# A transformer layer with gathered and dense experts: VectorE's selections in step, fewer drains, and a counter in place of a drain

### Which function is being tuned?

```python
q = (t @ peer_wq).reshape(ntok, PEER_HEADS, 2, PEER_HALF)          # 8 heads
s = jnp.einsum('thpd,hpnd->thpn', q, peer_subkeys)                 # 2 halves x 128 keys
s1, i1 = lax.top_k(s[:, :, 0], PEER_TOPK)                          # 16 of 128
s2, i2 = lax.top_k(s[:, :, 1], PEER_TOPK)
cand = (s1[..., :, None] + s2[..., None, :]).reshape(ntok, PEER_HEADS, 256)
cidx = (i1[..., :, None] * PEER_N_KEYS + i2[..., None, :]).reshape(ntok, PEER_HEADS, 256)
top, pos = lax.top_k(cand, PEER_TOPK)                              # 16 of 256
idx = jnp.take_along_axis(cidx, pos, axis=-1)
gate = jax.nn.softmax(top, axis=-1)
...
u = peer_u[ib]                                                     # 16 rows of 1024 per token and head
a = jax.nn.gelu(jnp.einsum('thkd,td->thk', u, tb), approximate=False)
vv = peer_v[ib]
return jnp.einsum('thk,thkd->td', gb * a, vv)
```

### What does the change do?

Three edits in VectorE's queue.

1. Stages q0 and q1 of a selection take both key halves in step. q0 finds the best 8 of each half and blanks them out, q1 the next 8 of each. The two instructions of a kind, one per half, don't depend on each other and have no drain between them. `s_scr`, which lets the next scores be loaded, is raised in q0, not in q1.
2. Drains at the end of stages, of `pair_up`, `keys_of` and `idx_of`, and behind each weigh are gone. Drains stand instead at the beginning: in `select_stage`, `dense_gates`, `weights` and `dense_weights`.
3. A weigh depends on the weigh before it through `yf`. With the drain gone it waits on the counter `s_vu` that the weigh before it raises. As it already waits for its v row, this is a separate wait in the queue ahead of it.

VectorE's queue before has 1051 drains and after 708; separate waits are 14 and 269.

```diff
@@ pair_up
                 nc.vector.tensor_scalar(ntop, top[:, 0:1], -1.0, None, ALU.mult).then_inc(ready, 1)
-                dve.drain()
@@ keys_of, idx_of
                 nc.vector.tensor_reduce(dst, pick, mybir.AxisListType.X, ALU.add)
-                dve.drain()
...
                 keys_of(keys)
+                dve.drain()
                 nc.vector.scalar_tensor_tensor(out=idx[:, n % 4, :], in0=keys[:, :, 0], scalar=float(NKEYS),
                                                in1=keys[:, :, 1], op0=ALU.mult, op1=ALU.add).then_inc(s_idx, 1)
-                dve.drain()
@@ select_stage
                 scores = sc_ring[:, j % 2]
+                dve.drain()
                 if q == 0:
...
-                    top16(scores[:, 0, :], best[:, 0, :], besti[:, 0, :], rest[:, 0, :])
+                    for p in range(2):
+                        nc.vector.max(best[:, p, 0:8], scores[:, p, :])
                     dve.drain()
+                    for p in range(2):
+                        nc.vector.max_index(besti[:, p, 0:8], best[:, p, 0:8], scores[:, p, :])
+                        last = nc.vector.match_replace(out=rest[:, p, :], in_to_replace=best[:, p, 0:8],
+                                                       in_values=scores[:, p, :], imm_value=LOWEST)
+                    last.then_inc(s_scr, 1)
                 elif q == 1:
-                    top16(scores[:, 1, :], best[:, 1, :], besti[:, 1, :], rest[:, 1, :]).then_inc(s_scr, 1)
+                    for p in range(2):
+                        nc.vector.max(best[:, p, 8:16], rest[:, p, :])
                     dve.drain()
+                    for p in range(2):
+                        nc.vector.max_index(besti[:, p, 8:16], best[:, p, 8:16], rest[:, p, :])
@@ weigh
                 y, coef = yf[:, n % 2, :], expof[:, n % 4, s:s + 1]
+                if n + s > 0:
+                    dve.wait_ge(s_vu, TOPK * n + s)
...
                     nc.vector.scalar_tensor_tensor(out=y, in0=v, scalar=coef, in1=y, op0=ALU.mult,
                                                    op1=ALU.add).then_inc(s_vu, 1)
-                dve.drain()
```

### What did one profiled run look like?

One profiled execution on the slowest core, in us unless ns is written; L12 is line 12 of the kernel. 1 busy time (PEld: TensorE's weight loads), 2 busy tenths in 40 slices (PEclk: granted clock), 3 DMA queues, 4 the chain that ended last, 5 costly groups with the idle time before them and its releaser, 6 DMA issues.

```text
span 1595.4 us, 16354 instructions
## 1 busy us (share of the span) xinstructions
PE 1387.8 (87%) x5099; PEld 910.3 (57%) x5099; DVE 1213.6 (76%) x2476; ACT 281.0 (18%) x618; POOL 664.0 (42%) x578
## 2 busy tenths in 40 slices
PE   2999999989999999999999457799999979999700
PEld 2374767564578888888888346644444334444300
DVE  4641455857989888888899899996767768676688
ACT  2313001011212121212111258820000000000001
POOL 1004201236744443344445630035556556656670
PEclk8999999999999999999999779999999989999955
DMA  9944112378899999999999950059999999999983
GB/s 342 410 172 169 43 40 92 106 273 307 280 362 365 362 360 357 360 353 373 372 403 382 352 183 1 1 219 409 398 410 407 409 407 404 404 408 409 358 304 121
DMA packets 138924, 474.12 MB, mean 297 GB/s; under 512 B 15019, under 2 KB 30933, under 8 KB 134741
## 3 DMA queue, kind: packets, MB, share of 16 engines
q0 software_dynamic: 75648, 274.24, 45.8%
q1 hardware_dynamic: 59334, 194.65, 31.8%
q10 hardware_dynamic: 3856, 4.19, 0.8%
HBM read 464.64 MB, written 8.39 MB: 296 GB/s over the span
## 4 chain that ended last, share of the span: by engine, by line
DVE 48%; DMA 20%; PE 18%; issue 8%; POOL 3%; DVEq 3%; ACT 0%; POOLq 0%; ACTq 0%
DMA rings<-in_peer_v,idx 18%; DVE yf L1086 13%; DVE rings L1065 11%; PE pa L1258 6%; DVE temps L1112 4%; POOL rings L501 3%; PE pb L1382 3%; DVE big L1123 2%; PE pb L1258 2%; DVE temps L974 2%; DVE temps L978 2%; DVE temps L972 2%; DVE temps L975 1%; DMA rings<-in_peer_u,idx 1%; DVE temps L1004 1%
## 5 line engine op out<-in xcount | busy, mean ns | idle before, releaser
L501 POOL DMA_INDIRECT rings<-in_peer_v,idx x256 | 306.8, 1198 | 518.2 <-DVE yf L1086 477.1
L1065 DVE CUSTOM_DVE_ANT_0 rings<-rings,h2f 128x1024 f32<-128x1024 f32 x256 | 322.4, 1263 | 97.5 <-DMA rings<-in_peer_u,idx 77.2
L501 POOL DMA_INDIRECT rings<-in_peer_u,idx x256 | 286.2, 1118 | 240.8 <-DVE idx L1012 100.0
L1086 DVE SCALAR_TENSOR_TENSOR yf<-rings,temps,yf 128x1024 f32<-128x1024 f32 x254 | 325.5, 1282 | 70.3 <-DMA rings<-in_peer_v,idx 67.8
L1551 PE MATMUL pa<-rings,big 128*128 128x512 f32 x256 | 123.8, 607 | 14.8 <-DMA rings<-in_peer_v 14.0
L1551 PE MATMUL pb<-rings,big 128*128 128x512 f32 x256 | 120.3, 592 | 0.0
L1551 PE MATMUL pb<-hT,big 128*128 128x512 f32 x256 | 120.3, 592 | 0.0
L1551 PE MATMUL pa<-hT,big 128*128 128x512 f32 x256 | 120.3, 592 | 0.0
L1258 PE MATMUL pa<-hT,big 128*128 128x256 f32 (+2 forms) x368 | 118.2, 479 | 0.0
L1523 PE MATMUL pc<-hT,rings 128*128 128x256 f32 x512 | 113.1, 379 | 0.0
L1523 PE MATMUL pb<-hT 128*128 128x256 f32 x512 | 113.1, 379 | 0.0
(11 more groups left out here) (219 smaller groups left out, 1637.6 us busy)
## 6 DMA issues: line engine op xcount, KB each, us to landing
rings<-in_peer_ut SPq DMA_DIRECT2D x64, 512.0 KB, 6.9
hT<-in_peer_ut SPq DMA_DIRECT2D x64, 512.0 KB, 6.7
rings<-in_peer_v SPq DMA_DIRECT2D x64, 512.0 KB, 6.8
hT<-in_peer_v SPq DMA_DIRECT2D x64, 512.0 KB, 6.8
big<-in_w_mod SPq DMA_DIRECT2D x24, 1024.0 KB, 10.1
big<-in_w_in SPq DMA_DIRECT2D x12, 1024.0 KB, 5.8
big<-in_wq_tiles SPq DMA_DIRECT2D x8, 1024.0 KB, 6.5
big<-in_w_out SPq DMA_DIRECT2D x1, 4096.0 KB, 16.5
```

Source lines behind the costliest of these rows:

```text
L501: pool.indirect_dma_start(ring, None, table[:, :], bass.IndirectOffsetOnAxis(ap=idx_col, axis=0)).then_inc(landed, 16)
L1065: nc.vector.tensor_tensor_reduce(out=u, in0=u, in1=h2f[:, n % 2, :], scale=1.0, scalar=0.0, op0=ALU.mult, op1=ALU.add, accum_out=dots[:, n ...
L1086: nc.vector.scalar_tensor_tensor(out=y, in0=v, scalar=coef, in1=y, op0=ALU.mult, op1=ALU.add).then_inc(s_vu, 1)
```

### How fast was the old version?

| | us |
|---|---|
| median of 3 runs | 1593.81 (1591.35 to 1596.53) |
| the profiled execution's own time | 1597.28 |
| its span | 1595.4 |
| TensorE busy | 1387.8 (87%) |
| VectorE busy | 1213.6 (76%) |
| GpSimd busy | 664.0 (42%) |
| ScalarE busy | 281.0 (18%) |

### What was predicted before the run?

VectorE bounds up to the dense weights, transfers behind them. Saving 32.2 us starts group 8 at 843.0; transfers let dense weights start at 904; 904 + 664.5 = 1568.5 span, 26.9 less than before, so 1567, range 1556 to 1581.

### Faster or slower?

| | before | after |
|---|---|---|
| median, us | 1595.17 (4 runs) | 1567.43 (4 runs, 1565.72 to 1569.97) |
| profiled execution, us | 1597.28 | 1569.97 |
| its span, us | 1595.4 | 1567.9 |
| VectorE busy, us | 1213.6 | 1188.2 |

What follows compares the result with a forecast made beforehand.

Steps and rivals of the forecast that it cites:

- A drain is worth 0.15 to 0.21 us: VectorE's instruction borders: each removed drain saves 0.15 to 0.21 us, from +0.09 with one to -0.08 without.
- the gaps are the engine's own: Rival, VectorE's borders: it empties itself between any instructions, so gaps stay and time is 1594; chance 0.05.
- 32.2 us up to group 8: VectorE before group 8: 31.5 from selections + 1.7 from plain rows - 1.0 for doubled drains, start 843.0 instead of 875.25.
- the first term: VectorE's selections before group 8: 22 x 1.43 us = 31.5 us, with 1.02 of each 1.43 from q0 and q1.
- A drain behind a drain: Between dense gates and from last gate to stage: second drain costs 0.07 us, 14 places, 1.0 us lost.
- The added wait costs nothing: Ahead of 254 multiply-adds: zero, covered by the 1.23 us dot; also zero for 19 back-to-back ones, ends -1 and +3.4 us.
- Group 8 is held by transfers: Group 8 beside the first stream: 12.1 rows at 4.13 us, then 3.9 at 3.09; dense weights start at 904.
- the squeeze: Group 8's gathers beside the stream: rows slow to 4.13 us each; landed data when it begins takes off 1 us.
- The list of what could be late: Before the dense weights: TensorE's transposes and ScalarE's copies, 2.1 us together, through at 895, not binding at 904.
- Behind the dense weights nothing is gained: From dense weights to the end: transfers bound it, so removed drains buy nothing and 664.5 us stays.
- Full gain: Rival, group 8: landed rows in the rings carry it, TensorE's 895 binds, 36 us less, 1558; chance 0.09.
- The starved stream: Rival, TensorE's blocks between 760 and 893: faster gathers starve the first stream, ending it at 935, time 1600; chance 0.06.

Runs made afterwards that it cites:

- in step alone: Kernel before with only q0 and q1 taking both key halves in step, all trailing drains kept: 1581.04 us, ratio 0.9908.
- counter alone: Kernel before with a counter wait replacing the drain behind each multiply-add, drains added ahead of stages and gates, halves not in step: 1592.99 us, ratio 0.9995.
- bundle: Changed kernel with ScalarE's work for group 7 put after block 116 of the first stream instead of 123: 1570.01 us, ratio 0.9848.
- bundle_half: Changed kernel with ScalarE's group 7 work after block 116 instead of 123, and blocks 96 to 127 of the first stream loading half their columns: 1561.38 us.
- half_stream: Changed kernel with blocks 96 to 127 of the first stream loading only half of their columns: 1564.83 us, ratio 0.9815.
- late_old: Changed kernel with groups 9 to 17 on the old queue (halves one after the other, old drains, no counter): 1565.62 us, ratio 0.9817.
- mix16: Changed kernel with the 16 rows of group 9 spread over the dense weights, one behind every 15 tokens: 1561.08 us, ratio 0.9801.

### Why was the prediction right, and where its steps were off?

**A drain is worth 0.15 to 0.21 us.** Right: -0.07 to -0.09 at the borders whose drain went. The rival by which the gaps are the engine's own has fallen with the result and with the half of it that one edit brought alone. The prediction read the section of the Trainium skill that it names ("VectorE: DVE Perf Modes", "The DRAIN you can't avoid") as a rule without exception. The same section of the Trainium skill says that a next instruction that is not held starts earlier. The -0.09 of the trace agrees with that. The drains removed here are instructions in the program's own queue, and their price is the one measured.

**32.2 us up to group 8.** Right in sum, in part by luck: 875.25 became 843.29, 32.0 us less. Group 3 starts here, before and after:

```profile
478.87 1.23 DVE L1065 CUSTOM_DVE_ANT_0 rings<-rings,h2f 128x1024 f32<-128x1024 f32 x1
```

```profile
474.99 1.23 DVE L1076 CUSTOM_DVE_ANT_0 rings<-rings,h2f 128x1024 f32<-128x1024 f32 x1
```

From there to group 8's first dot it was 396.4 us before, 382.1 in step alone and 368.3 after: 28.1 less, 14.3 of it by the order. For these 18 selections the prediction's prices give 18 x 1.43 + 1.7 - 1.0 = 26.4, and 10.8 for the order. So the first term was sized too small: by the median times from multiply-add to dot, q0 and q1 together took 4.02 us before, 3.31 in step and 2.90 after. The order saved 0.71 a selection for the 0.60 taken, and the two trailing drains 0.41 for 0.42; q2 and q3 saved 0.21 and 0.20, as forecast. Left out was the 0.02 us that a short instruction behind a drain is longer. A drain behind a drain was sized too large, 0.07 for 0.05. The rest of the 32.0 is group 2, 8.0 us shorter where 4 x 1.43 = 5.7 were forecast, and a later start of it, 388.6 us for 384.5. Neither is a saving to count on: in the counter's kernel group 2 was 5.0 us shorter, where its edit is worth nothing, and in the nine other executions with the changed queue up to there group 2 starts between 383.7 and 391.2. Errors of up to 4 us, of both signs, made the sum look better than its terms.

**The added wait costs nothing.** Right for the rows with a dot between (counter alone). For the back-to-back ones, VectorE's timeline of after, then of before:

```profile
1516.71 13.79 DVE L1100 SCALAR_TENSOR_TENSOR yf<-rings,temps,yf 128x1024 f32<-128x1024 f32 x10
```

```profile
1544.22 5.42 DVE L1086 SCALAR_TENSOR_TENSOR yf<-rings,temps,yf 128x1024 f32<-128x1024 f32 x4
```

Ten take 13.79 us, (13.79 - 1.28) / 9 = 1.39 apart; before, four take 5.42, 1.38 apart. The wait is 0.01 us dearer than the drain, as the 0.10 worked out from a hand-over and a sequencer step had it.

**Group 8 is held by transfers.** 904 forecast, 905.24 measured, and the reason holds (bundle, bundle_half), though not its parts. By the stream's end 13 rows were done, not 12.1: in the first nine VectorE waited only 3.4 us for rows, so the squeeze came later than assumed, and 6.8 of the 10.2 us lie behind 886. The rows behind the stream's end did not return to 3.09 us; the last dots start at 890.95, 894.90, 898.90 and 902.58. There the first blocks of the second stream, issued from 884 on, keep the transfers at their rate (columns as in rows 1):

```profile
895.00:900.00 5.00, 0.86 (x6) 0.62 (x6) 3.52 (x4) 3.90 (x12) 4.35 (x3) 0.87 1.03 410
900.00:905.00 5.00, 0.00 (x0) 0.00 (x0) 3.75 (x6) 0.00 (x0) 3.18 (x4) 0.50 1.02 403
```

The two errors largely cancel. One bound was missed on the way: ScalarE's place in the stream. The list of what could be late named TensorE's transposes and ScalarE's copies but not the exponentials that the gates of row 8 wait for; they come at 879.8, after block 123, and VectorE met them 1.7 us early. It cost nothing only because the rows would have come late anyway. With transfers to spare it becomes a bound: in half_stream VectorE waits 5.8 us for it.

**Behind the dense weights nothing is gained.** Right: 662.7 us against 664.5, and late_old is no slower.

**The rivals.** Full gain did not come, since the rings' landed rows do not carry group 8; with a lighter stream and ScalarE's work earlier it nearly did (446 of 445). The starved stream did not come: TensorE took 442.2 us for the first stream before and after (450.60 to 892.8, 452.32 to 894.5), with transfers of 403 GB/s beside it in 800:850 of after.

### What carries over to other kernels?

Price a drain at the border: the distance between one instruction's end and the next one's start, with a drain and without, in the same trace; times the number of drains on the stretch in which the engine is the bound, and on no other. Then look for what stands a few microseconds behind it (a ring's supply, another engine's work placed by a table), because a saving of 32 us left 26 here, and the next bound was two at once. A row moved out of a transfer-bound stage gives back its bytes at the rate of the stretch that disappears, not at the rate that the row had beside others; the runs with 8 and with 16 rows moved bear this out to within some 3 us.

### What did the runs show of the hardware?

- A short instruction behind a drain is itself about 0.02 us longer (MATCH_VALUE_LOAD 0.092 against 0.072, MAX8 over 128 scores 0.295 against 0.276); the dot is 0.01 longer (1.226 against 1.216).
- Two drains in a row cost 0.05 us more than one, not the 0.07 of rows 5: between two dense gates the next instruction starts 0.139 us behind the end of the one before in after and in counter, with two drains, and 0.091 in before, with one.
- A multiply-add that waits for its predecessor's own counter through a separate wait starts 0.10 us behind its end, a drain 0.09.
- A gather beside the full stream took 9.7 us from issue to landing (after, 843:893, median), 7.2 beside the halved one (bundle_half), and 6.0 behind the second stream at 299 GB/s (after, 1478:1515).
- With rows between the tokens of the dense weights, TensorE's granted clock in 950:1000 was 0.73 (mix16) in place of 1.00, with TensorE busy 30.48 of 50 us in place of 37.22. From the start of the dense weights to that of the second stream it took 48.0 us more, where the rows and the selection alone were priced at 47; VectorE was busy 49.14 of the 50 us and set the pace.
